# A half-height product in the scores of stick-breaking attention, on two halves of the array's rows

## The edit

In steps of over 512 columns, in the first seven of the eight pairs, the two banks still get a 128-row product with k's high part. The product with k's low part takes only q's high part, 64 rows: for the first bank from partitions 0 to 63, for the second from partitions 64 to 127. For that a copy of q's high part is loaded into partitions 64 to 127 of a new tile, `q_upper`; its space comes from an unused tile, which shrinks. The product of q's low part with k's low part is left out in these steps.

```diff
@@ -1134,7 +1134,8 @@
     out_tile = sb("out", [P, 2, S])
     v_raw, sigm = sb("vraw", [P, S]), sb("sigm", [P, S])
     q_both, k_twice = sb("q", [P, 2, S], F32R), [sb(f"k{a}", [P, 2, S], F32R) for a in range(2)]
-    y_tile, beta, _ = sb("y", [P, S]), sb("beta", [P, 3, S]), sb("gap", [P, 3, S])
+    y_tile, beta, _ = sb("y", [P, S]), sb("beta", [P, 3, S]), sb("gap", [P, S])
+    q_upper = sb("qupper", [P, 2, S], F32R)
     v_both, wth, w_raw = sb("v", [P, 2, TB, 2, 64], F32R), sb("wth", [P, TB, HALF], F32R), sb("w", [P, 2, D])
     ring = Ring(nc, "sb", consts, w_raw, w_hi, w_lo)
     rest, padded = sb("rest", [P, 3, S + 1]), sb("padded", [P, CONV - 1 + S])
@@ -1145,6 +1146,7 @@
     ps_t = ctx.enter_context(nc.psum_tensor("sb_pst", [P, 2, HALF], F32))
     ps_y = ctx.enter_context(nc.psum_tensor("sb_psy", [P, HALF], F32))
     qk_loaded = [sem(f"qkld{a}") for a in range(2)]
+    upper_loaded = [sem(f"upperld{a}") for a in range(2)]
     v_loaded, begins_set = sem("vld"), sem("begins")
     scores, beta_done, keep_done, scanned, weighted = (
         sem(n) for n in ("scores", "beta", "keep", "scanned", "weighted"))
@@ -1169,6 +1171,7 @@
     EVENTS = N + Y_LAG
     FILL = SB_PAIRS * PER
     PASSES = KB * 3
+    TILED_PAIRS = SB_PAIRS - 1
     AT_STEP = (11, 13, 15, 17, 19, 21, 23, 25)
     fill_from = [0]
     for i in range(N):
@@ -1219,6 +1222,10 @@
         for half in range(2):
             to = slice(64 * half, 64 * half + 64)
             sp.dma_start(q_both[to, a].bitcast(F32), qk[half, p + Q0, rows]).then_inc(qk_loaded[a], 16)
+
+    def load_q_upper(sp, p, a):
+        rows = slice(64 * a, 64 * a + 64)
+        sp.dma_start(q_upper[64:128, a].bitcast(F32), qk[0, p + Q0, rows]).then_inc(upper_loaded[a], 16)
 
     def load_k(sp, p, a):
         rows = slice(64 * a, 64 * a + 64)
@@ -1256,6 +1263,9 @@
         load_k(sp, 0, 1)
         sp.wait_ge(before.p_done[4], before.pairs)
         load_v(sp, 0)
+        sp.wait_ge(before.p_done[3], before.pairs)
+        load_q_upper(sp, 0, 0)
+        load_q_upper(sp, 0, 1)
 
     def sync(sp, later):
         def store(m):
@@ -1285,10 +1295,14 @@
                     sp.wait_ge(scores, p * STEPS + TB)
                     load_q(sp, p + 1, 0)
                     load_k(sp, p + 1, 0)
+                    if p + 1 < TILED_PAIRS:
+                        load_q_upper(sp, p + 1, 0)
             if at == 0 and 1 <= p < SB_PAIRS:
                 sp.wait_ge(scores, p * STEPS)
                 load_q(sp, p, 1)
                 load_k(sp, p, 1)
+                if p < TILED_PAIRS:
+                    load_q_upper(sp, p, 1)
             if at == Y_LAG + 1 and p >= 1:
                 sp.wait_ge(y_out, p * 4)
                 sp.dma_start(y[Y_SB + p - 1], y_tile[:]).then_inc(stored, 16)
@@ -1350,6 +1364,19 @@
                 pe.wait_ge(beta_done, i)
             cols = (t + 1) * P
             first = S - cols
+            if cols > HALF and p < TILED_PAIRS:
+                if t == HALF // P:
+                    pe.wait_ge(upper_loaded[a], 16 * (p + 1))
+                chunks = ((0, HALF), (HALF, cols))
+                q_cols = slice(t * P, (t + 1) * P)
+                for c, e in chunks:
+                    nc.tensor.matmul(ps_z[:, c:e], q_both[:, a, q_cols], k_twice[a][:, 0, first + c:first + e],
+                                     start=True, stop=False)
+                for (c, e), q_hi, rows in zip(chunks, (q_both, q_upper), (slice(0, 64), slice(64, 128))):
+                    last = nc.tensor.matmul(ps_z[:, c:e], q_hi[rows, a, q_cols],
+                                            k_twice[a][rows, 1, first + c:first + e], start=False, stop=True)
+                last.then_inc(scores, 1)
+                return
             for c in range(0, cols, HALF):
                 e = min(cols, c + HALF)
                 for part in range(2):
```

## The computation

```python
def stick_breaking_attention(q, k, v):          # (B, H, S, Dh), in blocks of 128 queries
...
        z = jnp.einsum("bhqd,bhkd->bhqk", q_blk, k).astype(jnp.float32) * scale
        causal = key_pos[None, :] < q_pos[:, None]
        log_beta = jax.nn.log_sigmoid(z)
        log_keep = jnp.where(causal, jax.nn.log_sigmoid(-z), 0.0)
        suffix = lax.cumsum(log_keep, axis=3, reverse=True) - log_keep
        w = jnp.where(causal, jnp.exp(log_beta + suffix), 0.0)
        return jnp.einsum("bhqk,bhkd->bhqd", w.astype(v.dtype), v)
```

## The kernel as it stood

| | |
|---|---|
| Profiled execution | 2655.68 us, span 2653.9 us |
| TensorE products busy | 2578.3 us (97%), 12624 |
| TensorE weight loads busy | 2159.1 us (81%) |
| VectorE busy | 1868.1 us (70%) |
| ScalarE busy | 1190.0 us (45%) |
| GpSimd busy | 1310.1 us (49%) |
| Score products (line 1356) | 384, from 326.9 to 1059.7 us |

### One profiled run, no edit

One profiled execution on the slowest core, in us unless ns is written; L12 is line 12 of the kernel. 1 busy time (PEld: TensorE's weight loads), 2 busy tenths in 40 slices (PEclk: granted clock), 3 DMA queues, 4 the chain that ended last, 5 costly groups with the idle time before them and its releaser, 6 DMA issues. The chain is left out here.

```text
span 2653.9 us, 35246 instructions
## 1 busy us (share of the span) xinstructions
PE 2578.3 (97%) x12624; PEld 2159.1 (81%) x12624; DVE 1868.1 (70%) x2063; ACT 1190.0 (45%) x2097; POOL 1310.1 (49%) x810
## 2 busy tenths in 40 slices
PE   8999999999999999899999999999998999999998
PEld 7888888888888888788888787878886888888886
DVE  7766477677777767787878666654358888677567
ACT  5533144444444444666666454442244222244443
POOL 4222255454554545488878733454500766534224
PEclk9999999999999999899999999999999999999999
DMA  4644542434333242467766744433331444376674
GB/s 179 198 160 174 160 133 94 130 96 135 103 110 124 93 135 90 139 193 207 211 194 196 247 150 148 154 133 123 127 143 48 161 161 159 136 244 211 208 248 147
DMA packets 208107, 411.52 MB, mean 155 GB/s; under 512 B 19648, under 2 KB 100160, under 8 KB 207936
## 3 DMA queue, kind: packets, MB, share of 16 engines
q1 hardware_dynamic: 207936, 409.27, 46.6%
HBM read 289.01 MB, written 120.19 MB: 154 GB/s over the span
## 5 line engine op out<-in xcount | busy, mean ns | idle before, releaser
L1512 POOL TENSOR_TENSOR sb_beta<-sb_beta,sb_rest 128x128 f32<-128x128 f32 (+7 forms) x128 | 164.0, 1281 | 355.1 <-DVE sb_rest L1570 355.1
L1337 PE MATMUL sb_psg<-uh,sb_wl 128*128 128x512 f32 x768 | 309.7, 403 | 0.0
L1337 PE MATMUL sb_psg<-ul,sb_wh 128*128 128x512 f32 x768 | 304.1, 396 | 0.0
L1337 PE MATMUL sb_psg<-uh,sb_wh 128*128 128x512 f32 x768 | 303.4, 395 | 0.0
L3353 PE MATMUL ff_ps<-ff_mh,ff_total 128*128 128x512 f32 x896 | 278.6, 392 | 4.2 <-DVE ff_total L3856 4.2
L1570 DVE TENSOR_TENSOR_SCAN sb_rest<-sb_rest,sb_begins 128x128 f32<-128x128 f32 (+7 forms) x128 | 196.5, 1535 | 102.7 <-ACT sb_rest L1452 101.9
L3353 PEld LDWEIGHTS ff_ps<-ff_mh,ff_total 128*128 128x128 f32 x896 | 169.6, 189 | 40.3 <-issue 5.0
L2498 PE MATMUL first_ps<-uh,mg_wh 128*128 128x512 f32 x480 | 193.8, 404 | 5.8 <-DVE ul L2703 4.9
L2498 PE MATMUL first_ps<-ul,mg_wh 128*128 128x512 f32 x480 | 188.8, 393 | 0.0
L2498 PE MATMUL first_ps<-uh,mg_wl 128*128 128x512 f32 x480 | 188.5, 393 | 0.0
L3353 PE MATMUL ff_ps<-ff_ml,ff_total 128*128 128x512 f32 x448 | 175.6, 392 | 0.0
(11 more groups left out here) (442 smaller groups left out, 7223.6 us busy)
## 6 DMA issues: line engine op xcount, KB each, us to landing
sb_w<-in_w_in SPq DMA_DIRECT2D x48, 512.0 KB, 4.6
scratch_proj<-sb_out SPq DMA_DIRECT2D x48, 512.0 KB, 2.9
ff_w<-in_w_down SPq DMA_DIRECT2D x96, 256.0 KB, 3.5
sb_k<-scratch_qk SPq DMA_DIRECT2D x64, 256.0 KB, 6.1
ssd_arow<-scratch_decay SPq DMA_DIRECT2D x32, 512.0 KB, 5.5
mg_gate<-scratch_proj SPq DMA_DIRECT2D x32, 512.0 KB, 3.6
ff_w<-in_w_up SPq DMA_DIRECT2D x32, 512.0 KB, 3.7
mg_w<-in_w_branch SPq DMA_DIRECT2D x30, 512.0 KB, 4.5
```

The source lines that it names most:

```text
L1337: last = nc.tensor.matmul(ps_g[:, h], l[:, s, k], r[:, k, h * HALF:(h + 1) * HALF], start=(k == 0 and j == 0), stop=(k == KB - 1 and j == 2))
L1512: nc.gpsimd.tensor_tensor(beta[:, i % 3, 0:cols], beta[:, i % 3, 0:cols], rest[:, i % 3, 0:cols], ALU.mult).then_inc(weighted, 1)
```

## Measured

The kernel needs nearly the same time, 0.3% more.

The changed kernel took 2668.23 us, the median of 17 runs (2663.34 to 2671.2), against 2660.92 us for the kernel before in the same comparison: a ratio of 1.003 with a 95% interval of 1.0023 to 1.0036, 7.3 us slower. The profiled execution took 2663.34 us, its span 2661.6 us.

What follows compares the result with a forecast made beforehand. TensorE alone was taken to bound the stick-breaking stage. Row-count changes cost 12 us, saved columns gave 6 us, net 6 us slower: 2667 us predicted, between 2654 and 2674 us.

Steps and rivals of the forecast that it cites:

- TensorE sets the time here: Stick-breaking stage, about 326 to 1062 us: TensorE alone sets the time, busy 99.61 of 100 us; step costs pass on.
- the two 64-row products run beside each other: In the 56 steps: if wholly side by side, each step loses its second bank's columns, 0.14 us in the mean.
- the cost of the two changes: Between 128 and 64 rows in each of 56 steps: 0.22 us a step, 12 us in all.
- the 32-row place: Earlier trace, 32-row products from 76.00 us: 0.09 us lost going in, some 0.10 to 0.19 going out.
- what the steps save: Second bank's columns in 56 steps: 0.14 us, taken as 0.11 since second weights load behind the first; 6 us.
- the rival of the forecast: In 56 steps, weights load behind running product: changes free, 0.14 us kept each, 2653.3 us; 0.2 for over 0.2% faster.

## Afterwards

### Why the prediction was right, and which of its terms were not

**The main cause.** Changing between 128-row and 64-row products costs TensorE about 0.41 us for each pair of changes, and the change makes 56 such pairs. Weights for the other row count are not loaded while the product before runs: both 64-row loads and the first 128-row load behind them start only when the next product starts, and the loader is idle for 0.35 and 0.25 us ahead of them with nothing else to wait for. With the new order and loads but 128 rows throughout, the kernel took 2661.02 us against 2659.28 us for the kernel before, a difference that the runs do not resolve (ratio 0.9998 to 1.0016); with four changes in a step instead of two, each bank's 64-row product right behind its 128-row one, it took 2697.21 us. The changed kernel took 2668.23 us, 7.3 us more than before.

The Trainium skill, page "TensorEngine Tiling (Array Packing)", section "Tiling Modes", says that changing the tiling mode, as against changing the tile, drains TensorE. What this trace shows fits that: 0.41 us for the pair of changes, and nothing extra for a second 64-row product on the other half or on the same one. Whether TensorE is drained it does not show, since the ends of products are modelled.

**Right for the larger part: TensorE sets the time here, so what a step costs it passes into the whole.** TensorE was busy for 99.61 us of a stretch of 100 us before and for 100.00 us after. But the forecast had all of it passing on, and of 12.6 us added in the steps some 8 did (see what a wait gives back, below).

**Right: the two 64-row products run beside each other.** In a 1,024-column step of the changed kernel both start at 742.27 us, and the next work starts 0.43 us later. Put on the same half of the rows, they took 0.66 us, and the kernel 2673.63 us. The Trainium skill, page "TensorE: Matmul & The Clock Gate", Part 3, has products on different row groups starting within about 4 ns of each other; the trace, read to 10 ns, agrees.

**Too small: the cost of the two changes.** The forecast took 0.22 us a step from the neighbourhood of some 32-row products earlier in the kernel: 0.09 going in, 0.10 to 0.19 coming out. Measured, either way costs about 0.20: 0.09 us until the load starts, and 0.11 us for the load itself, which no longer hides behind the product before. The forecast left out the exposed load going in, 0.11 us, and took only part of the way out. The weight loads of the 32-row place, which the forecast did not read, also start with their products, at 76.00 and 76.61 us (timeline of the kernel before, then the line view of the 32-row products):

```profile
76.00 0.57 PEld L719 LDWEIGHTS fr_ps<-ident,fr_p 32*128 32x128 f32 x8
76.61 0.30 PEld L613 LDWEIGHTS fr_ps<-fr_tiles,fr_fh 128*128 128x128 f32 x2
...
L719 PE MATMUL fr_ps<-ident,fr_p x8: 221/222/243, 76.0 to 76.5; 32*128 32x32 f32 x8
```

But the longest of the 32-row products lasted only 0.02 us more than the median one (243 against 222 ns), where a 64-row product behind a change lasts 0.11 us more than the usual 0.39. So the size of the load going in was not to be had from that place. 0.41 us in 56 steps is 23 us, not 12.

**Too small: what the steps save.** The forecast took 0.11 us a step for the second bank's columns. A second bank of 128 columns cost more before than its columns: such a step of 640 columns took 0.91 us, of which 0.23 is the next product, while its 1,280 streamed columns make 0.55 us. Taking 0.41 from each size after (0.74, 0.79, 0.83 and 0.91 us) and comparing with before (0.91, 0.92, 1.04 and 1.14), the saving is 0.18 us in the mean, 10 us in 56 steps and not 6.

**Missing: what a wait gives back.** Before the change, TensorE waited for VectorE at eight of the 15 steps of 384 columns whose scores are followed by weighted values, those in every second head; the 15 took 1.02 us in the mean. After it, VectorE is ready earlier relative to TensorE, and they take 0.71 us: 4.6 us come back over 15 steps. The kernel before with a plain extra product of 512 columns in the same 56 steps, and no 64-row work at all, shows the same 0.71 us and is 8.1 us slower, not 12.5. So what the wait gives back does not depend on the row count. Had the steps become shorter, as in the rival of the forecast (changes are free, 2653.3 us), this wait might have taken part of the gain; no run here had shorter steps, so that is not shown.

Cost 23 us, saving 10 us and 4.6 us given back make some 8 us slower; the forecast had 12 less 6. Two terms, each about half of their size, and one that was missing came out near the right sum, at 2667 us against 2668.23 us. The direction rested on the right mechanism, the closeness on errors that cancelled.

### What to carry to other kernels

By these numbers half-height products pay only where many of them stand in a row, which no run here tried: a change from 128 to 64 rows and back cost 0.41 us here, as much as 950 streamed columns at 0.43 ns, while the packing spared 128 to 512 columns for each pair of changes. Keep the work of one row count together, and look for the price in the records of the weight loads: a load that starts with its product instead of before it is exposed. And in a stage that one engine fills to 99%, look for its small waits before taking a longer or shorter step at its full price; here eight waits of 0.6 to 1.0 us returned over a third of what was added.

### What the runs showed that was not expected

The price is paid in both directions and in equal size: with four changes in a 1,024-column step the products started 0.43, 0.42 and 0.42 us apart, whether 64 rows followed 128 or the other way round, where 0.225 us is the usual spacing. And the second 64-row product on the same 64 rows cost just its columns, with its load started 0.11 us behind the first one and hidden.
